# One hybrid pooling and mLSTM layer: the per-chunk steps reordered, with other fillers, banks and helpers

**Profile.** How to read it: one execution, slowest core, us unless ns; L and a number is a source line. 1 busy time by engine, 2 the same in 40 slices (tenths; PEclk the granted TensorE clock), 3 DMA queues, 4 the chain that set the end, 5 groups by cost and what they waited for, 6 DMA issues and landing times.

```text
span 870.4 us, 15520 instructions; the slowest of 8 cores (858.5 to 870.4 us)
## 1 busy us (share of the span) xinstructions
PE 743.8 (85%) x4528; PEld 385.5 (44%) x4528; DVE 434.5 (50%) x1009; ACT 300.3 (35%) x637; POOL 120.1 (14%) x255
## 2 busy tenths in 40 slices
PE   1998899999899999989999889999768778778763
PEld 1644444545345555545554545555323333333321
DVE  2855355264625665546655556544533454353542
ACT  3643323333225444444444444444321221211111
POOL 2520000000001221111221121110111011011120
PEclk9999899999999999999999999999878988898998
DMA  8994030133053235327252573422557222433484
GB/s 214 266 190 86 3 59 2 26 51 67 19 101 70 73 76 130 88 41 168 73 122 86 74 102 118 107 65 64 119 95 223 73 96 74 146 88 106 122 49 169
DMA packets 51889, 84.81 MB, mean 97 GB/s; under 512 B 5190, under 2 KB 40130, under 8 KB 51794
## 3 DMA queue, kind: packets, MB, share of 16 engines
q1 hardware_dynamic: 46338, 64.41, 27.6%
q0 software_dynamic: 5472, 19.42, 14.9%
HBM read 75.83 MB, written 27.85 MB: 119 GB/s over the span
## 4 chain that ended last, share of the span: by engine, by line
PE 57%; DVE 21%; issue 10%; DMA 8%; ACT 2%; DVEq 1%; POOL 1%; SPq 0%; ACTq 0%; POOLq 0%
PE ps L656 33%; PE ps L1228 10%; DVE reg_a L1134 4%; DVE reg_a L1097 4%; DMA yT<-xp 3%; DVE yT L1199 3%; DMA xnT<-xp 3%; DVE stt L1149 2%; PE ps L941 2%; PE ps L676 2%; DVE xnT L1262 2%; PE ps L1076 2%; PE ps L960 2%; DVE xnT L1244 2%; PE ps L992 2%
## 5 line engine op out<-in xcount | busy, mean ns | idle before, releaser
L656 PE MATMUL ps<-xnT,wslot 128*128 128x512 bf16 (+2 forms) x1920 | 392.1, 353 | 9.1 <-ACT reg_a L772 4.9
L656 PEld LDWEIGHTS ps<-xnT,wslot 128*128 128x128 bf16 x1920 | 169.0, 99 | 177.7 <-issue 23.7
L1228 PE MATMUL ps<-wslot,yT 128*128 128x512 bf16 x544 | 146.6, 426 | 50.6 <-DVE yT L1199 23.6
L1149 DVE BATCH_NORM_STATS2 stt<-ps 128x6 f32<-128x256 f32 x68 | 29.3, 431 | 175.2 <-PE ps L1076 175.2
L1228 PEld LDWEIGHTS ps<-wslot,yT 128*128 128x128 bf16 x544 | 55.4, 107 | 130.2 <-issue 89.1
L1167 POOL TENSOR_TENSOR stt<-stt,mhalf 128x1 f32<-128x1 f32 x68 | 37.3, 549 | 468.8 <-DVE stt L1160 468.8
L1184 ACT ACTIVATE reg_a<-ps,stt 128x256 bf16<-128x256 f32 x68 | 38.2, 563 | 111.3 <-POOL stt L1169 111.3
L871 DVE SCALAR_TENSOR_TENSOR yT<-ps,cst,yT 128x512 bf16<-128x512 f32 (+1 forms) x40 | 26.5, 670 | 64.4 <-ACT yT L781 59.7
L1007 DVE SCALAR_TENSOR_TENSOR reg_a<-ps,EX,cst 128x128 bf16<-128x128 f32 x68 | 23.9, 351 | 66.1 <-PE ps L992 53.3
L960 PE MATMUL ps<-wslot,xnT 128*128 128x256 bf16 (+1 forms) x432 | 56.0, 273 | 0.4
L982 ACT ACTIVATE reg_a<-ps,EX 128x256 bf16<-128x256 bf16 (+1 forms) x68 | 32.0, 471 | 50.4 <-PE ps L964 50.4
(11 more groups left out here) (165 smaller groups left out, 798.7 us busy)
## 6 DMA issues: line engine op xcount, KB each, us to landing
reg_a<-sC SPq DMA_DIRECT2D x64, 256.0 KB, 3.6
C_sample<-reg_a SPq DMA_DIRECT2D x64, 256.0 KB, 2.7
wslot<-wi POOLq DMA_DIRECT2D x28, 512.0 KB, 9.9
yT<-xp SPq DMA_DIRECT2D x16, 512.0 KB, 12.4
xnT<-xp SPq DMA_DIRECT2D x16, 512.0 KB, 10.5
y_prompt<-xnT SPq DMA_DIRECT2D x16, 512.0 KB, 5.5
wslot<-wo POOLq DMA_DIRECT2D x8, 512.0 KB, 9.9
C_prompt<-reg_a SPq DMA_DIRECT2D x4, 256.0 KB, 8.9
```

Of the source, the lines that this page charges most:

```text
L656: ins = pe.matmul(out=ps[:, bank, 0:n], lhsT=wt[:, k, f0:f0 + 128], rhs=xnT[:, k, c0:c0 + n], start=(k == 0), stop=(k == 7))
L1149: dve.bn_stats(out=s[:, 0:6], in_=ps[:, bank, 0:256]).then_inc(*tick("dve_st", i, 0))
L1228: ins = pe.matmul(out=ps[:, bank, :], lhsT=yT[:, ic, c0:c0 + 128], rhs=wt[:, o0:o0 + 512], start=(ic == 0), stop=(ic == 15))
```

**Timings so far.**

- time, median of 3 runs: 864.57 us (864.43 to 864.6)
- span of the profiled execution, slowest core: 870.4 us
- PE busy: 743.8 us (85%)
- DVE busy: 434.5 us (50%)
- ACT busy: 300.3 us (35%)
- POOL busy: 120.1 us (14%)
- mean granted TensorE clock of that core: 0.953
- chain that ended last: PE 57%, DVE 21%, issue 10%, DMA 8%

**Reference program.**

```python
proj = rms_norm(h, norm_w) @ w_in                      # 1024 -> 7176
u_a, z_a, q, k, v, o, z_b, i_pre, f_pre = split(proj)
pooled = trailing_mean(u_a, windows (2, 4, 8, 16)) - u_a
y_a = (pooled @ w_pool) * pool_scale * silu(z_a)
# mLSTM, 4 heads of 256, over chunks; C is 256x256 a head, n is 256
s = (q @ k.T) * W                                      # W: decay weights, causal
num = inter * (q @ C) + s @ v
qn = inter * (q @ n) + s.sum(-1)
ht = num / maximum(abs(qn), exp(-m_t))
C = decay * C + (w_end * k).T @ v
n = decay * n + (w_end * k).sum(0)
y_b = layer_norm(ht) * mhln_w * sigmoid(o) * silu(z_b)
h = rms_norm(h + concat(y_a, y_b) @ w_out)
```

**Modification.**

- `fill`: the gates of a head are made in that head's own steps, head 0's too, and no longer in the head before or in the pooling branch. The first five steps of head 3 get its gates, the last blocks of q and k, and v of chunks 3 to 16. Output tiles begin one step later, with 71 steps in all.
- v (`V`) stays in banks 0 and 1, claimed at the end of a step; the transposed k (`KT`) goes to bank 7, shared with the sample update `US`. Head 3's v of chunks 3 to 16 is no longer made in head 2.
- `pe_H5` stands ahead of `pe_NR`, and `dve_H5` ahead of the statistics and the state update.
- The bf16 copy of the state is made by ACT (`act_Cbf`), not by DVE.
- For each sample sequence POOL makes a full 128-token weighted k (`kwm`) and a zero-padded band of q (`band`); `pe_T1` uses all 128 rows and columns of the array where it used 32.
- Four buffers, not six, hold sample states C, each loaded again one step after its store was issued; weights have nine slots, not eight, and other times of loading.

```diff
-NCF = 6
+NCF = 4
...
 def fill(h, t):
 
-    if t == 0:
-        return ([(x, 2 * h + 2 + dc, 4) for dc in range(2) for x in ("o", "z")], []) if h < 3 else ([], [])
-    if t in (1, 2):
-        x = ("q", "k")[t - 1]
-        return ([(x, 2 * h, 3)], [(x, 2 * h + 1, 3)]) if h > 0 else ([], [])
     if h == 3:
+        if t == 0:
+            return gate_pair(3, 0, 0) + gate_pair(3, 1, 0), v3_units(3, 6)
+        if t == 1:
+            return qk_pair("q", 3, 3) + qk_pair("k", 3, 3), gate_pair(3, 0, 4) + gate_pair(3, 1, 4)
+        if t == 2:
+            return gate_pair(3, 0, 1) + gate_pair(3, 1, 1), gate_pair(3, 0, 2) + gate_pair(3, 1, 2)
         if t == 3:
-            return [("nout",)], []
-        return [("out", t - 4, 0)], [("out", t - 4, 1)]
-    if t <= 10:
-        dc, b = divmod(t - 3, 4)
-        return [("o", 2 * h + 2 + dc, b)], [("z", 2 * h + 2 + dc, b)]
-    b, i = divmod(t - 11, 2)
-    x = ("q", "k")[i]
-    first = [(x, 2 * h + 2, b)]
-    second = [(x, 2 * h + 3, b)]
-    if t == 11:
-        first = [(y, 2 * h + 2 + dc, 4) for y in ("q", "k") for dc in range(2)] + first
-    if h == 2:
-        second += [("v3", 3 * (t - 11) + i) for i in range(3)]
-    return first, second
+            return gate_pair(3, 0, 3) + gate_pair(3, 1, 3), v3_units(6, 10)
+        if t == 4:
+            return v3_units(10, 14), v3_units(14, 17) + [("nout",)]
+        return [("out", t - 5, 0)], [("out", t - 5, 1)]
+    if t < 2:
+        a = gate_pair(h, t, 0)
+    elif t < 4 and h > 0:
+        a = qk_pair("qk"[t - 2], h, 3)
+    elif t < 6 and h == 0:
+        return [(gate_pair(0, 0, 1) + gate_pair(0, 1, 1))[t - 2]], []
+    elif t < 6:
+        a = gate_pair(h, t - 4, 1)
+    elif t < 8:
+        a = qk_pair("qk"[t - 6], h + 1, 0)
+    elif t < 10:
+        a = gate_pair(h, t - 8, 2)
+    elif t < 12:
+        a = qk_pair("qk"[t - 10], h + 1, 1)
+    elif t == 12:
+        a = gate_pair(h, 0, 3)
+    elif t == 13:
+        return gate_pair(h, 1, 3), gate_pair(h, 0, 4) + gate_pair(h, 1, 4)
+    elif t == 14:
+        a = qk_pair("q", h + 1, 2)
+    elif t == 15:
+        return [("k", 2 * h + 2, 2)], qk_pair("q", h + 1, 4)
+    else:
+        return [("k", 2 * h + 3, 2)], qk_pair("k", h + 1, 4)
+    return [a[0]], [a[1]]
...
 def fill_late(s):
 
-    return [("out", s - 55, 0)], [("out", s - 55, 1)]
+    return [("out", s - 56, 0)], [("out", s - 56, 1)]
...
-NSTEP = 70
+NSTEP = 71
...
-    rotate(units_u(1) + units_c(0) + units_fm("oz", 0), range(4))
-    rotate(units_u(2) + units_c(1) + units_fm("oz", 1), range(4))
+    rotate(units_u(1) + units_c(0), range(4))
+    rotate(units_u(2) + units_c(1), range(4))
...
+        if s < 68 and t == 0:
+            rotate([("V", h, SC)], range(2))
+            seq += [(("KT", h, SC), 7), (("S", h, SC), 2)]
         rotate(before, range(2))
         if s < 68:
-            if t == 0:
-                rotate([("vk", h, SC)], range(2))
-                seq.append((("S", h, SC), 2))
-                rotate([("vk", h, 0)], range(2))
-            else:
-                rotate([("vk", h, t)], range(2))
+            seq.append((("KT", h, t), 7))
+            if t >= 1:
                 seq.append((("S", h, t), 2))
         rotate(after, range(2))
...
+        if s >= 1:
+            h1, t1 = step_of(s - 1)
+            if h1 < 4:
+                if t1 >= 1:
+                    seq.append((("NR", h1, t1), 3))
+                seq.append((("U", h1, t1), 4))
+                if t1 == 1:
+                    seq.append((("NS", h1), 6))
+                if t1 >= 1:
+                    seq.append((("US", h1, t1 - 1), 7))
+        if s < 68 and uses_v(h, t):
+            rotate([("V", h, t)], range(2))
...
+        def pe_KT(pe, h, ct):
+
+            c0, L = CHUNKS[ct]
+            pe_claim(pe, ("KT", h, ct))
             b = 4 if ct in (0, SC) else (ct - 1) // 4
             pe.wait_ge(*is_free(("k", 2 * h + 1, b)))
+            out = kt_out(ct)
             for dc in range(2):
-                ins = pe.transpose(out=psb(bank)[0:L, 512 + 128 * dc:640 + 128 * dc], in_=kT[:, dc, c0:c0 + L], identity=ident[:, :])
-            ins.then_inc(*tick("pe_vk", h, ct))
-
...
-        def act_vk(act, h, ct):
+                ins = pe.transpose(out=out[:, 128 * dc:128 * dc + 128], in_=kT[:, dc, c0:c0 + L], identity=ident[:, :])
...
+        def act_KT(act, h, ct):
             L = CHUNKS[ct][1]
...
                 if 17 * h + ct >= 2:
                     act.wait_ge(*due("pe_U", *divmod(17 * h + ct - 2, 17)))
-                act.activation(out=kw_of(h, ct)[0:L, :], in_=psb(bank)[0:L, 512:768], func=AF.Copy, scale=ex(2, ct, h)[0:L]
-                               ).then_inc(*freed(("vk", h, ct)))
+                act.activation(out=kw_of(h, ct)[0:L, :], in_=kt_out(ct), func=AF.Copy, scale=ex(2, ct, h)[0:L]).then_inc(*freed(("KT", h, ct)))
...
+        def pool_seq(pool, h, j):
+
+            J = 16 * h + j
+            if j == 0:
+                pool.wait_ge(*due("pool_qs", h))
+                pool.wait_ge(*due("dve_W", h))
+                pool.wait_ge(*is_free(("KT", h, SC)))
+            if J >= 2:
+                pool.wait_ge(*due("pe_T1", *divmod(J - 2, 16)))
+            pool.tensor_copy(out=band[J % 2][:, :, 120:128], in_=qs[:, :, 8 * j:8 * j + 8]).then_inc(*tick("pool_band", h, j))
+            pool.tensor_scalar(out=kwm[J % 3][:, :], in0=ktok[h % 2][:, :], scalar1=Wf[h % 2][:, j:j + 1], scalar2=None,
+                               op0=ALU.mult).then_inc(*tick("pool_kwm", h, j))
...
         def pe_NR(pe, h, ct):
             c0 = out_c0(ct)
             pe_claim(pe, ("NR", h, ct))
             pe.wait_ge(*is_free(("S", h, ct)))
-            pe.wait_ge(*due("dve_Cbf", h, ct - 1))
-            if h < 3:
-                pe.wait_ge(*due("act_va", h, ct))
+            v_ready(pe, h, ct)
             pe.matmul(out=ps[:, 3, 0:257], lhsT=s_of(ct)[:, :], rhs=v_of(h, ct)[:, 0:257], start=True, stop=False)
+            pe.wait_ge(*due("act_Cbf", h, ct - 1))
             for dc in range(2):
                 ins = pe.matmul(out=ps[:, 3, 0:257], lhsT=qT[:, dc, c0:c0 + 128], rhs=C_bf[(ct - 1) % 2][:, dc, 0:257], start=False, stop=(dc == 1))
...
@@ -1093,16 +1168,18 @@
                     dve.wait_ge(*due(f"Cout{h % 2}", h - 2))
                 dve.tensor_copy(out=C[:], in_=ps[:, 4:6, 0:257]).then_inc(*freed(("U", h, ct)))
             else:
-                dve.wait_ge(*due("dve_Cbf", h, ct - 1))
+                dve.wait_ge(*due("act_Cbf", h, ct - 1))
...
-                dve.wait_ge(*is_free(("U", h, ct)))
-                if ct >= 2:
-                    dve.wait_ge(*due("pe_NR", h, ct - 1))
-                elif h >= 1:
-                    dve.wait_ge(*due("pe_NR", h - 1, 15 + ct))
-                dve.tensor_copy(out=C_bf[ct % 2][:, :, 0:257], in_=C[:]).then_inc(*tick("dve_Cbf", h, ct))
+
+        def act_Cbf(act, h, ct):
+
+            act.wait_ge(*is_free(("U", h, ct)))
+            if ct >= 2:
+                act.wait_ge(*due("pe_NR", h, ct - 1))
+            elif h >= 1:
+                act.wait_ge(*due("pe_NR", h - 1, 15 + ct))
+            act.activation(out=C_bf[ct % 2][:, :, 0:257], in_=C_st[h % 2][:], func=AF.Copy).then_inc(*tick("act_Cbf", h, ct))
...
         def pe_T1(pe, h, j):
 
             J = 16 * h + j
-            g, v = divmod(j, 4)
-            if j == 0:
-                pe.wait_ge(*due("dve_zq", h))
-                pe.wait_ge(*due("act_kwm", h))
+            pe.wait_ge(*due("pool_band", h, j))
             pe.wait_ge(*due("act_Csb", h, j))
             for dc in range(2):
-                pe.matmul(out=ps[32 * g:32 * g + 32, 6, 0:256], lhsT=zq[:, dc, 128 * v + 32 * g:128 * v + 32 * g + 32], rhs=Csb[J % 2][:, dc, :],
-                          start=False, stop=(v == 3 and dc == 1))
+                pe.matmul(out=ps[:, 6, 0:256], lhsT=band[J % 2][:, dc, 120 - 8 * j:248 - 8 * j], rhs=Csb[J % 2][:, dc, :],
+                          start=False, stop=(j == NSEQ - 1 and dc == 1))
             pe_claim(pe, ("US", h, j))
+            pe.wait_ge(*due("pool_kwm", h, j))
             for dc in range(2):
-                ins = pe.matmul(out=ps[:, 7, 256 * dc:256 * dc + 256], lhsT=kwm[32 * g:32 * g + 32, v, 128 * dc:128 * dc + 128],
-                                rhs=v_of(h, SC)[32 * g:32 * g + 32, 0:256], start=True, stop=True)
+                ins = pe.matmul(out=ps[:, 7, 256 * dc:256 * dc + 256], lhsT=kwm[J % 3][:, 128 * dc:128 * dc + 128], rhs=v_of(h, SC)[:, 0:256],
+                                start=True, stop=True)
             ins.then_inc(*tick("pe_T1", h, j))
 
...
         def dve_H5(dve, h, ct):
             c0 = out_c0(ct)
+            b = 4 if ct == SC else (ct - 1) // 4
             dve.wait_ge(*due("pe_H5", h, ct))
...
-                            pe_NS(pe, h1)
-                        else:
-                            pe_NR(pe, h1, t1)
-                        pe_U(pe, h1, t1)
-                        if t1 >= 1:
```

(199 more changed lines are left out.)

264 lines of the change are left out of this document (104 added, 160 removed), and 7 rows, old and new, of the table W_SLOT.

**Forecast.** TensorE was taken to bound the steps, waiting for VectorE where it waits. The sum was 864.6 - 40 - 14 - 10 - 12 + 14 + 4 = 806.6 us, given as 805 us, range 780 to 840.

**Outcome.** New time over old: 0.9395, so faster.

The changed kernel takes 811.21 us (median of 4 runs, 809.13 to 815.15) against 864.5 us: a ratio of 0.9395, 95% interval 0.9363 to 0.9427, 53 us less. It was forecast at 805 us in a range of 780 to 840. The profiled execution spans 807.6 us on its slowest core.

A forecast was written before the change was run, and what follows sets the result against it.

The forecast's parts named there:

- The waits of the output stage: Output stage: of 45.4 us that TensorE waits for the gate product and the bank-freeing addition, 40 us would go.
- The reason given for the addition: Output tiles: transposed k leaves banks 0 and 1, so each half gets its own bank; wait of 21.8 us before.
- The first reason given for the product: Output tiles: turning now stands ahead of the statistics, so the gated product is ready; wait of 23.6 us before.
- the other reason given: Output tiles: a tile is projected a step later, so the gated product is there; same wait of 23.6 us.
- The clock: TensorE over some 220 us: with the waits gone, half of the missing 0.14 of clock returns, about 12 us won.
- Head 3's first steps: Head 3's start, almost without filler before: gates moved there fill TensorE's idle time, 10 us won.
- The pooling branch: Pooling branch: without the gates that covered VectorE, TensorE loses 7 us, twice: 14 us.
- Heads 0 to 2: Reordering wins 14 of the 15.0 us S waits; GpSimd's work, k in bank 7 and late state loads cost 4.
- Its case of a slower kernel: 64 sample-sequence steps each wait about 2 us for GpSimd or late state: 128 us lost, about 915 us; slower, chance 0.06.

**Why the prediction was right, and in which step it was wrong.**

The time fell within the range, 6 us from the forecast, but three terms were off and made up for each other: the clock was sized too low, heads 0 to 2 went the other way, and the shapes of the sample sequences' matmuls were left out. That the sum came out so near is luck in part.

**The main cause.** The gain is the output stage. With that stage alone put back (output tiles one step earlier, transposed k in the output's banks, the product behind the updates, the second addition and the scaling of the last tile) the kernel took 873.8 us, 62 us more than the changed 811.2 and 1.1% more than the kernel before. In the changed kernel a tile's step is 8.2 us, against 13.5 in most tiles of the kernel before, and TensorE idles 0.05 us in it, against 3.0.

**The waits of the output stage, 40 us forecast.** Right: 45.4 us of waits fell to 2.2. The reason given for the addition, that k leaves the banks of the output, held: with k alone back in them, 1.3 us of wait a tile came back. The first reason given for the product, that turning stands ahead, was not borne out. With turning alone put behind the updates again the time did not change measurably (ratio 0.938 against 0.940). With turning late, the tile a step earlier and the banks shared, the product still came in time; the wait came back, 27.6 us in all, only when on VectorE the second addition and the scaling also stood between the updates and the product, and the state's bf16 copy among the updates. So the order of the whole VectorE queue did it, not the place of the turning. Whether the other reason given, the later start of the tiles, would have done it alone no run shows.

**The clock, 12 us forecast.** Mis-sized, too low. The granted clock went from 0.87 over the last stage to 0.97, and in a typical tile from 0.87 to 1.00, the upper level of 2.4 GHz. The forecast assumed that half of the missing clock would return; in the tiles all of it did. Two steps of the kernel before, with the same waits, took 13.54 us at 0.87 and 11.84 at 1.00, so the clock cost 1.7 us a tile, and about 16 us over the nine of 13 tiles in which it fell. The whole stage gives an upper bound of 26 us (0.13 of 254 us less 0.03 of 220). Both are estimates. With the bank's wait of 1.3 us alone the clock stayed at 1.00; with the product's wait of about 2 us beside it, it was 0.87, as before. But the two waits brought it down in eight of ten tiles of the kernel before and not in the other two, and the product's wait alone was not tried. The Trainium skill, "TensorE: Matmul & The Clock Gate", section "A second HAM failure mode: psum-queue depth-cycling", tells of a kernel in which small idle times between groups of matmuls made TensorE change between its two clock levels again and again; the trace of the output stage before agrees, with two waits a tile, a clock of 0.50 in the part behind them and 1.00 in the rest.

**Head 3's first steps, 10 us forecast.** Right: with head 3's gates made in head 2 again the kernel was 11 us slower (ratio 0.952), with the output step unchanged at 8.2 us and a clock of 1.00.

**The pooling branch, 14 us lost forecast.** Right: TensorE waits 19.2 us there for a copy that waits for VectorE's pooled product, 4.9 before, so 14.3 us more. The stage's mean, corrected for 29 us of gates moved out, is 13 us longer.

**Heads 0 to 2, 14 us won and 4 lost forecast.** Wrong. S did stop waiting for the product (15.0 us to 4.3), but at equal work these heads became 6 us longer, not 10 shorter. New waits took its place, so that TensorE idled 34.9 us in them, against 25.7: 9.8 us of v behind the third gate of a crowded step, and waits behind ScalarE, which itself waits 12.5 us for sample states loaded one step ahead. The clock of these heads, 0.99 to 1.00 before, fell to 0.96 to 0.97, at most another 10 us. With a fifth state buffer and the crowded step's first gate product ahead of the updates, heads 0 to 2 took 25 us less at a clock of 0.98 to 1.00, and the whole kernel fell to a ratio of 0.898, about 776 us. The prediction named the late load of the state as what could make the kernel slower, but priced it, with GpSimd's work and bank 7, at 4 us. Its case of a slower kernel, 2 us of wait in each of 64 steps, did not come: no wait of TensorE is put down to GpSimd, and the states cost ScalarE 12.5 us in all. The 915 us named for it had left out the 14 us of the pooling branch.

**The sample sequences' matmuls, nothing forecast.** They now use the whole array instead of 32 rows or columns. In the trace, three starts of each step came 0.3 us closer together in all, about 19 us over 64 steps, an estimate. Without this, heads 0 to 2 would have lost about 20 us and not 6.

The last stage gave 83 us at equal work where 62 were forecast (waits, clock and filling). Waits 3 us larger, the clock 4 or more, the closer starts 5, and two waits for output weights that went away, 5 us, make up most of the difference. That surplus covered the 16 us or so that heads 0 to 2 fell short. Bank 7 itself was a good choice: with k back in the fillers' banks the rebuilt steps took 58 us more (ratio 1.006), more than half of it in heads 0 to 2, where projections waited up to 3 us at a time for ScalarE to free a bank.

**What to carry to other kernels.**

Where two engines take turns in a loop, look at what the engine that answers late does ahead of the one result that the other waits for, over its whole queue, and give that result a full step of slack. Small waits in a step can cost more than their sum, because TensorE's clock may fall behind them: here 1.7 us beside 3.0 us of waits. When work moves between stages, compare stages at equal work and read which new wait ends last; a crowded step with one more use of a double buffer than it has buffers shows up as a wait of the next claim on the bank.

**What the runs showed of the hardware that was not expected.**

The same idle time did not always bring the same clock: with two waits a tile, of 1.7 and 1.3 us, the clock fell to the lower level (0.50) in a part of eight output tiles and not at all in two, and with the wait of 1.3 us alone the tiles kept 1.00. No wait of TensorE is put down to GpSimd's two new operations a step, 0.95 us and 0.21 us in the mean. Pairs of matmuls of the sample sequences with 32 rows or columns took longer than those that use the whole array: the start of such a pair, of the next, and of what follows came 0.31 to 0.33 us behind the start before, where pairs of the whole array follow at 0.22 us. The time of one matmul, 276 to 282 ns against 272, hides this.
